# Two channel tiles of a depthwise convolution by ScalarE products and GpSimd additions, in place of one tile by TensorE

**Trace summary.** The page is one execution under the profiler, slowest core; times in us unless marked ns, Lnnn a source line. Parts: engine busy times, 40 slices in busy tenths (PEclk is TensorE's granted clock), DMA queues, the critical chain, the costliest instruction groups (busy, mean ns, idle before and its releaser), DMA issues.

```text
span 2662.6 us, 25305 instructions
## 1 busy us (share of the span) xinstructions
PE 2430.7 (91%) x8407; PEld 1185.8 (45%) x8407; DVE 825.4 (31%) x1499; ACT 341.8 (13%) x551; POOL 490.5 (18%) x655
## 2 busy tenths in 40 slices
PE   6999999999988998899999979778898999999997
PEld 3444444444454444444444434335444444444443
DVE  3427172623161111111111159945411111111112
ACT  3010000101110111111111121031011111111111
POOL 0101010100002322322232200000123322232221
PEclk8999999999988999999999989987999999999999
DMA  9424343332056999999999540112499999999984
GB/s 351 157 95 142 111 137 116 110 143 77 30 217 235 352 344 342 366 356 342 342 355 322 199 142 0 63 51 89 179 349 346 365 339 358 342 349 351 338 298 145
DMA packets 164588, 622.12 MB, mean 234 GB/s; under 512 B 31136, under 2 KB 39424, under 8 KB 128830
## 3 DMA queue, kind: packets, MB, share of 16 engines
q1 hardware_dynamic: 112750, 510.09, 49.0%
q0 software_dynamic: 51792, 111.42, 15.2%
HBM read 617.08 MB, written 65.33 MB: 256 GB/s over the span
## 4 chain that ended last, share of the span: by engine, by line
PE 48%; DMA 34%; DVE 11%; issue 3%; ACT 2%; POOLq 0%; SPq 0%; POOL 0%; ACTq 0%; DVEq 0%
DMA sum_rows<-arena 23%; PE ps L1113 12%; DMA ring<-in_moe_w 8%; DVE arena L1703 5%; PE ps L979 5%; PE ps L989 4%; PE ps L1022 4%; PE ps L1009 3%; PE ps L1139 3%; PE ps L1051 2%; PE ps L1250 2%; PE ps L1106 2%; PE ps L1002 2%; DMA arena<-u_rows,arena 1%; PE ps L949 1%
## 5 line engine op out<-in xcount | busy, mean ns | idle before, releaser
L1113 PE MATMUL ps<-ring,arena 128*128 128x512 f32 x1200 | 587.6, 636 | 96.8 <-DMA ring<-in_moe_w 94.0
L1113 PEld LDWEIGHTS ps<-ring,arena 128*128 128x128 f32 x1200 | 230.9, 202 | 397.5 <-issue 393.4
L685 POOL DMA_INDIRECT sum_rows<-arena x134 | 216.1, 1613 | 866.7 <-DMA sum_rows<-arena 559.0
L1139 PE MATMUL ps<-ring,arena 128*128 128x512 f32 x600 | 270.7, 594 | 4.1 <-DVE arena L1653 4.1
L1658 DVE COPY arena<-ps 128x512 f32<-128x512 f32 x59 | 40.8, 691 | 641.3 <-PE ps L1106 641.3
L667 POOL COPY arena<-arena 128x1 int32 (+1 forms) x274 | 128.9, 470 | 484.3 <-issue 440.1
L1128 PE MATMUL ps<-ring,arena 128*64 128x256 f32 x1888 | 216.8, 382 | 0.0
L819 ACT ACTIVATE arena<-ps,arena 128x1024 f32<-128x1024 f32 (+1 forms) x134 | 124.1, 926 | 471.5 <-PE ps L1139 303.1
L1128 PEld LDWEIGHTS ps<-ring,arena 128*64 128x64 f32 x1888 | 130.5, 137 | 104.2 <-issue 44.7
L1106 PE MATMUL ps<-cst,arena 128*128 128x128 f32 (+1 forms) x1088 | 154.7, 280 | 21.9 <-DMA arena<-u_rows,arena 21.9
L674 POOL DMA_INDIRECT arena<-u_rows,arena x140 | 149.4, 1067 | 128.6 <-POOL arena L667 109.6
(11 more groups left out here) (279 smaller groups left out, 2100.1 us busy)
## 6 DMA issues: line engine op xcount, KB each, us to landing
ring<-in_moe_w SPq DMA_DIRECT2D x402, 1024.0 KB, 12.2
h<-in_mod_w POOLq DMA_DIRECT2D x80, 512.0 KB, 5.0
ring<-in_ret_w_in SPq DMA_DIRECT2D x8, 2048.0 KB, 11.2
ring<-in_conv_w SPq DMA_DIRECT2D x6, 2048.0 KB, 12.9
ring<-in_mod_w SPq DMA_DIRECT2D x4, 2048.0 KB, 21.1
ring<-in_ret_w_in SPq DMA_DIRECT2D x8, 1024.0 KB, 10.7
ring<-in_ret_w_out SPq DMA_DIRECT2D x4, 2048.0 KB, 7.8
ring<-in_shared_w SPq DMA_DIRECT2D x6, 1024.0 KB, 7.0
```

Source lines behind the costliest of these rows:

```text
L685: pool.indirect_dma_start(dst, bass.IndirectOffsetOnAxis(ap=idx_col[:, 2 + s:3 + s], axis=0), yb[:, s, 0:W] if halves else yb[:, s, :], No ...
L1113: last = pe.matmul(ps[:, 4 * s, :].rearrange("p (w n) -> p w n", w=2), xT[:, s, t, :], w[:, t], start=(t == 0), stop=(t == KT - 1))
L1139: last = pe.matmul(ps[:, (5, 2)[s] + half, :], ex_hT[:, s, f, :], w2[:, f, half * W:(half + 1) * W], start=(f == 0), stop=(f == FT - 1))
```

**Starting point.**

| | before |
|---|---|
| median of 3 executions | 2663.8 us (2661.34 to 2669.55) |
| the profiled execution's own time | 2664.73 us |
| its span in the trace | 2662.6 us |
| PE busy | 2430.7 us, 91% |
| DVE busy | 825.4 us, 31% |
| ACT busy | 341.8 us, 13% |
| POOL busy | 490.5 us, 18% |
| mean granted TensorE clock | 0.957 of full speed |

**Task.**

```python
def conv_module(hh, w1, b1, w_dw, b_dw, ln_g, ln_b, w2, b2):
    z = hh @ w1 + b1
    a, gate = jnp.split(z, 2, -1)
    u = a * jax.nn.sigmoid(gate)
    u = lax.conv_general_dilated(u, w_dw[:, None, :].astype(u.dtype), window_strides=(1,),
                                 padding=[(CONV_WIDTH // 2, CONV_WIDTH // 2)],
                                 dimension_numbers=('NWC', 'WIO', 'NWC'),
                                 feature_group_count=D_MODEL) + b_dw
    uf = u.astype(jnp.float32)
    mu = jnp.mean(uf, -1, keepdims=True)
    var = jnp.mean(jnp.square(uf - mu), -1, keepdims=True)
    uf = (uf - mu) * lax.rsqrt(var + LN_EPS) * ln_g.astype(jnp.float32) + ln_b.astype(jnp.float32)
    u = jax.nn.silu(uf.astype(u.dtype))
    return u @ w2 + b2
```

**Modification.** Tiles 2 and 5 are convolved by ScalarE and GpSimd, and tile 3 goes back to VectorE, which so has six tiles in place of seven; TensorE convolves none. For each tap ScalarE multiplies the shifted input by the tap's weight: the first product, with the bias, goes into `cacc`, the others into a ring of six buffers (`tap_prod`). GpSimd adds them up, even taps in `cacc`, odd ones in `pool_odd` (its first is a copy), and then adds the two: per tile one copy and 30 additions over 128x512. ScalarE's products stand in three portions per tile between its sigmoids, and wait for GpSimd where all six buffers hold products not yet added. The gated products of later tiles are now put between VectorE's taps by the number of taps done, one per 21.

```diff
-        tap_diag = view(13856, TAPS * P).rearrange("p (k n) -> p k n", k=TAPS)
+        TAP_PRODUCTS = 6
+        tap_prod = view(13856, TAP_PRODUCTS * SEQ).rearrange("p (k n) -> p k n", k=TAP_PRODUCTS)
+        pool_odd = view(13856 + TAP_PRODUCTS * SEQ, SEQ)
...
-        PE_TILE = 3
-        dve_tiles = [cc for cc in range(KT) if cc != PE_TILE]
+        POOL_TILES = (2, 5)
+        dve_tiles = [cc for cc in range(KT) if cc not in POOL_TILES]
...
             moe(0, "ret")
+            for n, cc in enumerate(POOL_TILES):
+                for k in range(1, TAPS):
+                    at_ = n * (TAPS - 1) + k
+                    src = tap_prod[:, (at_ - 1) % TAP_PRODUCTS, :]
+                    pool.wait_ge(s_prod, n * TAPS + k + 1)
+                    if k == 1:
+                        if n:
+                            pool.wait_ge(s_pool_tile, n)
+                        pool.tensor_copy(pool_odd, src).then_inc(s_padd, 1)
+                    else:
+                        if k >= 3:
+                            pool.wait_ge(s_padd, at_ - 2)
+                        sum_ = pool_odd if k % 2 else cacc[:, cc, :]
+                        pool.tensor_tensor(sum_, sum_, src, ALU.add).then_inc(s_padd, 1)
+                pool.wait_ge(s_padd, (n + 1) * (TAPS - 1))
+                pool.tensor_tensor(cacc[:, cc, :], cacc[:, cc, :], pool_odd, ALU.add).then_inc(s_pool_tile, 1)
             moe(1, "conv")
...
-                if 2 <= cc < 5:
-                    for k in range((cc - 2) * 11, min((cc - 1) * 11, TAPS)):
-                        act.activation(tap_diag[:, k, :], ident, ACT.Copy, scale=chp[:, PE_TILE, k:k + 1]).then_inc(s_diag, 1)
-            act.wait_ge(s_ptap, 1)
-            act.activation(cacc[:, PE_TILE, :], ps[:, 6, :], ACT.Identity, bias=chp[:, PE_TILE, TAPS:TAPS + 1]).then_inc(s_pout, 1)
+                if cc >= 2:
+                    n = (cc - 2) // 3
+                    first, last = ((0, 9), (9, 19), (19, TAPS))[(cc - 2) % 3]
+                    act.wait_ge(s_zin, POOL_TILES[n] + 1)
+                    for k in range(first, last):
+                        z_, w_ = zin[:, POOL_TILES[n], k:k + SEQ], chp[:, POOL_TILES[n], k:k + 1]
+                        if k == 0:
+                            act.activation(cacc[:, POOL_TILES[n], :], z_, ACT.Identity, bias=chp[:, POOL_TILES[n], TAPS:TAPS + 1], scale=w_).then_inc(s_prod, 1)
+                        else:
+                            if n * TAPS + k > TAP_PRODUCTS + n:
+                                act.wait_ge(s_padd, n * (TAPS - 1) + k - TAP_PRODUCTS)
+                            act.activation(tap_prod[:, (n * (TAPS - 1) + k - 1) % TAP_PRODUCTS, :], z_, ACT.Copy, scale=w_).then_inc(s_prod, 1)
...
-                if cc >= 5:
-                    for k in range((cc - 5) * 11, min((cc - 4) * 11, TAPS)):
-                        pe.wait_ge(s_zin, PE_TILE + 1)
-                        pe.wait_ge(s_diag, k + 1)
-                        last = pe.matmul(ps[:, 6, :], tap_diag[:, k, :], zin[:, PE_TILE, k:k + SEQ], start=(k == 0), stop=(k == TAPS - 1))
-                    if cc == KT - 1:
-                        last.then_inc(s_ptap, 1)
             pe.wait_ge(s_ccol, 1)
-            for n, cc in enumerate(dve_tiles[:-1] + [PE_TILE, KT - 1]):
-                if cc == PE_TILE:
-                    pe.wait_ge(s_pout, 1)
+            for n, cc in enumerate(range(KT)):
+                if cc in POOL_TILES:
+                    pe.wait_ge(s_pool_tile, POOL_TILES.index(cc) + 1)
                 else:
                     pe.wait_ge(s_tap, dve_tiles.index(cc) + 1)
                 last = pe.matmul(ps[:, 4, :], ones, cacc[:, cc, :], start=(n == 0), stop=(n == KT - 1))
...
             glu(0, 0)
+            glued = 1
+            done = 0
             for cc in dve_tiles:
-                dve.wait_ge(s_zin, cc + 1)
-                taps(cc, range(21))
-                for ahead in range(cc + 1, min(cc + 3 if cc + 1 == PE_TILE else cc + 2, KT)):
-                    glu(ahead, ahead % 2)
-                taps(cc, range(21, TAPS))
+                for k in range(TAPS):
+                    while glued < KT and (done > 21 * glued or (k == 0 and glued <= cc)):
+                        glu(glued, glued % 2)
+                        glued += 1
+                    if k == 0:
+                        dve.wait_ge(s_zin, cc + 1)
+                    taps(cc, [k])
+                    done += 1
                 dve.wait_ge(s_dve, st.n)
                 dve.tensor_tensor(tile(cacc, cc), tile(cacc, cc), lrs, ADD).then_inc(s_tap, 1)
-            dve.wait_ge(s_tap, KT - 1)
+            dve.wait_ge(s_tap, len(dve_tiles))
```

More of the change, by code:

```diff
@@ L393, in build @@
         s_tap, s_lpe, s_lact, s_ldve = sem("conv_taps"), sem("ln_products"), sem("ln_act_steps"), sem("ln_centred_and_scaled")
-        s_lnu, s_diag, s_ptap, s_pout = sem("conv_act"), sem("conv_tap_diagonals"), sem("conv_taps_pe"), sem("conv_taps_pe_out")
+        s_lnu, s_prod, s_padd, s_pool_tile = sem("conv_act"), sem("conv_tap_products"), sem("conv_pool_adds"), sem("conv_pool_tiles")
         s_cy = sem("conv_w2_product")
```

**Predicted.** VectorE's convolution taps were taken to bound the kernel: 65 us of turns with GpSimd less 21.45 for one tile gives 44 us more, perhaps softened to 30 to 40; forecast 2702 us, range 2640 to 2734.

**Effect.** Run time went up by 1.4%.

The kernel takes 2703.1 us (median; 2701.2 to 2705.9) where it took 2662.6 (2660.3 to 2669.6) on the same chip: a ratio of 1.0144, 95% interval 1.0128 to 1.0159, so 40.5 us more. The span of the profiled execution went from 2662.6 to 2701.1 us, +38.5.

A forecast was written before the change was run, and what follows sets the result against it.

The forecast's parts named there:

- the case in which both engines run side by side: VectorE and GpSimd both stream at once in the convolution, and the time ends at 2643 us; faster had chance 0.27.
- VectorE's taps bound the stage: Convolution: VectorE works without a gap from 1580.34 to 1731.36 us; TensorE, ScalarE and GpSimd are behind it.
- a tile less is worth 21.45 us: VectorE's convolution: six tiles in place of seven take 21.45 us away, alone giving about 2642 us.
- the two engines would take turns: Convolution: VectorE's two-input taps and GpSimd's SBUF reads need the same path, each GpSimd instruction delaying VectorE about 1.05 us.
- the other side: Convolution: both engines stream at once and the time ends at 2643 us; chance of faster 0.27.
- one GpSimd instruction takes about 1.2 us: GpSimd's additions over 512 columns: between 0.95 and 1.4 us each, taken as 1.2, so 62 take 74 us.
- 62 x 1.05 = 65 us: VectorE's convolution: 62 GpSimd instructions each delay VectorE by about 1.05 us, 65 us in all.
- the 0.12 that was to hide: VectorE's taps: with 543 ns streaming in a pitch of 663, only some 0.12 us of a turn hides.
- soften the loss from 44 us to between 30 and 40: Convolution: ScalarE's waits and GpSimd's pauses may reduce the 44 us loss to 30 to 40.
- The sum without softening: VectorE's convolution: 65 us of turns less 21.45 for the tile is 44 us more.
- TensorE's longer idle time: TensorE, idle longer after the change: adds at most a few us.

**Why the prediction was right, and where its terms were off.**

The change gave GpSimd two of eight channel tiles to add up, to relieve VectorE, whose taps set the end of the convolution stage. It made the kernel 40.5 us slower (2662.6 to 2703.1). The forecast was 2702 us, slower with a chance of 0.68. Its range, 2640 to 2734, also held the 2643 of the case in which both engines run side by side, so that the time fell into it says little; the experiments are what bears the mechanism out.

The main cause: a tap of VectorE that reads two operands from SBUF and an addition of GpSimd that reads SBUF do not run side by side. While GpSimd added, VectorE made one tap per 1.67 us in place of one per 0.663, which cost 51 us over 52 of its 174 taps, more than the 20.8 us that a tile less saved. With VectorE's running sums in PSUM, so that a tap reads SBUF once, and everything else kept, no tap exceeded 754 ns and the kernel took 2646.1 us, 14.5 below the kernel before in the same runs.

- That VectorE's taps bound the stage: right. That a tile less is worth 21.45 us: nearly, it was 20.8, because the tile's gated product stays with VectorE. Six tiles with nothing in their way took 132.9 us in that PSUM kernel, 18.1 below the seven tiles' 151.0, and the difference to 20.8 lies in first taps that are slower when written to PSUM.
- That the two engines would take turns: right. It had been read from two rows only, a two-input tap of 742 ns beside a one-input one of 480, and that was thin, hence the chance of 0.27 for the other side. That it takes two SBUF inputs is seen in the changed kernel itself: VectorE's gated products, with one operand in PSUM and one in SBUF, took 739 to 754 ns, amid additions too. The Trainium skill's page "SBUF — State Buffer", section "Who interferes with whom", says that a VectorE instruction with two SBUF inputs contends with a GpSimd instruction that reads SBUF and not with one that only writes it. The runs agree with both halves: 60 added additions made the kernel before 47.9 us slower, 60 fills in their place changed it by a ratio of 1.0006 (0.9996 to 1.0015).
- That one GpSimd instruction takes about 1.2 us: right for the 60 additions. Unhindered, one took 1.27 us, one per 1.23. The two copies took 0.61.
- The term 62 x 1.05 = 65 us for the turns: too large. It measured 53, made up of 51 on later taps and 2.0 on two first taps. The price of a turn was good (1.01 us in place of 1.05), though in part by luck: 1.2 us less the 0.12 that was to hide is 1.08, and what hid was 0.22 (0.663 for a tap and 1.23 for an addition, against 1.67 for both). The count was not: 52 taps and two first taps were slowed and not 62, as the two copies delayed no tap, being the ones kept waiting, and the other additions fell into VectorE's pauses or beside its gated products and sums.
- That ScalarE's waits and GpSimd's pauses might soften the loss from 44 us to between 30 and 40: the pauses did, within the 53; ScalarE's waits did not. GpSimd's first copy of each tile was kept waiting for 11 us, the six product buffers filled up, ScalarE stood still with its next sigmoid behind them, and VectorE waited 2.5 us for that, twice: 5.0 us more. Their net price is smaller: with the copies left out these waits were 1.6 us in all, and VectorE's stage only 1.1 us shorter, as more of its other instructions met an addition. The sum without softening was 44; the turns took 12 off it, and the waits, the smaller worth of a tile and the short instructions put 7 back, which makes the stage's 38.5. That the forecast stood 38 above the kernel before is therefore partly luck: the softening was a guess, and it came out by errors that cancel.
- TensorE's longer idle time: said to add at most a few. The layer norm took 1.2 us more and the product behind it 0.8, with the granted clock at 0.63 in place of 0.71 in the former, after TensorE had been idle for 82.6 us of VectorE's stage in place of 21.9. No run changed the idle time alone.

**What to carry to other kernels.**

Before moving element-wise work to GpSimd beside a VectorE that sets the end, count what each reads from SBUF: here 60 additions cost VectorE 53 us though GpSimd had been idle. If VectorE's instruction can take one of its operands from PSUM, the two run side by side; the same split then gained 0.6% in place of losing 1.4%. An instruction that VectorE needs soon (here a sigmoid) is better not queued behind work that GpSimd throttles, but this is the smaller matter: shortening such waits by 3.4 us gained 1.1 in the stage.

**What was not expected of the hardware.**

- The turns were not fair at the start. Five times in three kernels, the first reading instruction of GpSimd after an idle stretch waited through the whole unbroken row of VectorE's taps at full speed: a copy 11.5 and 10.9 us (0.61 us when unhindered), an addition 11.6 and 10.9 us (1.27 unhindered), and in the kernel with extra additions some 6 us. It went through only when VectorE paused before its tile's sum; from then on the engines alternated one for one. Why the alternation holds afterwards though the taps are as dense was not tested.
- A turn has no fixed price: tap and addition together took 1.67 us in the changed kernel, where the additions read two buffers, and 1.446 us where they read one buffer twice, each behind the last.
- The one-input taps, at 480 ns the fast form, were slowed by fills that only write (577 ns in the mean, up to 820), while the two-input taps were not. The Trainium skill's page "SBUF — State Buffer", section "Who interferes with whom", says that `tensor_scalar`, which these taps are, can enter a mode that contends with GpSimd for the whole pair of ports that the two share, and that pair has a write side; these numbers agree.
